# First layer: the order of the loads and of the column groups at the start

## The diff under test

The rotary tables of layer 0 are loaded and scaled in two halves of 512 positions. The load of slab 1 is issued behind the first halves and ahead of x's second half; x's second half follows in four transfers of two chunks each, with a semaphore each, and then the second halves of the tables. In the item list the four v tiles that stood between the eight groups on the first half and those on the second half are gone; v tiles are spread one by one behind the groups of the next two blocks (four in each instead of two). The squares of x's second half on GpSimd are spread over groups 5, 6 and 7, and its whole application stands behind group 7, ahead of the first group on that half.

```diff
     vs = [("v", l, s, t) for s in range(2) for t in range(8)]
-    nv = [2, 2, 2, 2, 2, 2, 0, 4] if l else [0, 4, 2, 2, 2, 2, 0, 4]
+    nv = [2, 2, 2, 2, 2, 2, 0, 4] if l else [0, 0, 4, 4, 2, 2, 0, 4]
...
                 groups.append(items)
-                if l == 0 and b == 1:
-                    if n == 3:
-                        groups += [[v] for v in here]
-                elif here and (n >= 1 or len(here) > 3):
+                if here and (n >= 1 or len(here) > 3):
                     groups.append([here.pop(0)])
...
-    extra = {5: [("nsa", l, 0, c, 1) for c in range(8)]}
-    extra[7] = [("nsq", l, 0, 1, c) for c in range(8)] + [("nrs", l, 0, 1), ("ntw", l, 0, 0, 1)]
+    extra = {i: [("nsa", l, 0, c, 1) for c in cs] for i, cs in ((5, (0, 1, 2)), (6, (3, 4, 5)), (7, (6, 7)))}
+    extra[6].append(("tabx", l, 1))
+    extra[7] += [("nsq", l, 0, 1, c) for c in range(8)] + [("nrs", l, 0, 1), ("ntw", l, 0, 0, 1), ("ntw", l, 0, 1, 1)]
     for c in range(8):
-        here = extra.setdefault(8 + c // 2, [])
-        here += ([("ntw", l, 0, c + 1, 1)] if c < 7 else []) + [("nap", l, 0, c, 1)]
+        extra[7] += ([("ntw", l, 0, c, 1)] if c > 1 else []) + [("nap", l, 0, c, 1)]
...
                     if n == 5:
-                        e.dma_start(out=tab[0], in_=cos_d).then_inc(tab_first, 16)
-                        e.dma_start(out=tab[1], in_=sin_d).then_inc(tab_first, 16)
-                        e.dma_start(out=xT[:, :, half(1)], in_=x_d[:, :, half(1)]).then_inc(x_ld[1], 16)
+                        e.dma_start(out=tab[0][:, half(0)], in_=cos_d[:, half(0)]).then_inc(tab_first[0], 16)
+                        e.dma_start(out=tab[1][:, half(0)], in_=sin_d[:, half(0)]).then_inc(tab_first[0], 16)
+                    if n == 6:
+                        for i in range(4):
+                            e.dma_start(out=xT[:, 2 * i:2 * i + 2, half(1)], in_=x_d[:, 2 * i:2 * i + 2, half(1)]) \
+                                .then_inc(x_ld[1 + i], 16)
+                        e.dma_start(out=tab[0][:, half(1)], in_=cos_d[:, half(1)]).then_inc(tab_first[1], 16)
+                        e.dma_start(out=tab[1][:, half(1)], in_=sin_d[:, half(1)]).then_inc(tab_first[1], 16)
                     b = slab_buf[it[1:]]
                     e.dma_start(out=slabs[b][:], in_=src_of[it[1]][it[2], it[3]]).then_inc(slab_ld[b], 16)
...
-                    if c == 0:
-                        e.wait_ge(x_ld[1], 16)
+                    if c % 2 == 0:
+                        e.wait_ge(x_ld[1 + c // 2], 16)
...
-                    e.wait_ge(tab_ld if n else tab_first, 32)
+                    e.wait_ge(tab_ld if i else tab_first[hf], 32)
```

More of the change, by code:

```diff
@@ L181, in mlp_order @@
     elif l + 1 < DEPTH:
-        out += [("tab", l + 1), ("tabx", l + 1)]
+        out += [("tab", l + 1), ("tabx", l + 1, 0), ("tabx", l + 1, 1)]
     for g, (m, hf) in enumerate(F2_ORDER):
@@ L210, in whole_order @@
         out += ([("ntw", 0, 0, c, 0)] if c > 1 else []) + [("nap", 0, 0, c, 0)]
-    out.append(("tabx", 0))
+    out.append(("tabx", 0, 0))
     for l in range(DEPTH):
@@ L426, in build_program @@
         const_sp, const_pool, ones_set, scb_ok, small_ok = sem("const_sp"), sem("const_pool"), sem("ones_set"), sem("scb_ok"), sem("small_ok")
-        x_ld = [sem("x_ld0"), sem("x_ld1")]
+        x_ld = [sem("x_ld0")] + [sem("x_ld1%d" % i) for i in range(4)]
         slab_ld = [sem("slab_ld%d" % i) for i in range(NS)]
@@ L432, in build_program @@
         att_ld, ones_ok, tab_ld, tab_ok = sem("att_ld"), sem("ones_ok"), sem("tab_ld"), sem("tab_ok")
-        tab_first = sem("tab_first")
+        tab_first = [sem("tab_first0"), sem("tab_first1")]
         lam_p, lam_mm, lam_e = sem("lam_p"), sem("lam_mm"), sem("lam_e")
@@ L1074, in dve_program @@
                 elif kind == "tabx":
-                    i = it[1] // 2
-                    e.wait_ge(tab_ld if n else tab_first, 32)
+                    l, hf = it[1:]
+                    i = l // 2
+                    e.wait_ge(tab_ld if i else tab_first[hf], 32)
                     for j in range(2):
-                        e.tensor_scalar(tab[2 + j], tab[j], qkg[:, 4 + 2 * j + i:5 + 2 * j + i], None, op0=ALU.mult) \
-                            .then_inc(tab_ok, 1)
-                        e.tensor_scalar(tab[j], tab[j], qkg[:, 2 * j + i:2 * j + i + 1], None, op0=ALU.mult) \
+                        e.tensor_scalar(tab[2 + j][:, half(hf)], tab[j][:, half(hf)],
+                                        qkg[:, 4 + 2 * j + i:5 + 2 * j + i], None, op0=ALU.mult).then_inc(tab_ok, 1)
+                        e.tensor_scalar(tab[j][:, half(hf)], tab[j][:, half(hf)],
+                                        qkg[:, 2 * j + i:2 * j + i + 1], None, op0=ALU.mult) \
                             ._wait_ge(tab_ok, 4 * n + 2 * j + 1).then_inc(tab_ok, 1)
@@ L1090, in dve_program @@
                     r = diff_nth(it)
-                    if r % 32 == 0:
-                        e.wait_ge(tab_ok, 4 * (l // 2 + 1))
+                    if r % 32 in (0, 8):
+                        e.wait_ge(tab_ok, 8 * (l // 2) + (8 if l or r % 32 else 4))
                     if r >= 2:
```

## The program it belongs to

```python
hs = rms_norm(ys, norm_mix_g[l]) * (1 + ms[1]) + ms[0]      # ms: adaLN from c @ w_ada
q, k, v = jnp.split(h @ w_qkv, 3, axis=-1)
q = rms_norm(q.reshape(B, T, DIFF_HEADS, 2, DIFF_DK), q_g)
k = rms_norm(k.reshape(B, T, DIFF_HEADS, 2, DIFF_DK), k_g)
qs = rope_2d(qs, ang_row, ang_col)                          # x1*cos - x2*sin, x2*cos + x1*sin
kls = rope_2d(kls, ang_row, ang_col)
new_dk.append(kp), new_dv.append(vp)                        # k and v are outputs too
```

## The kernel as it stood

| | |
|---|---|
| time before, median of 3 runs | 2072.01 us |
| profiled execution, span of its slowest core (7) | 2067.9 us |
| spans of the eight cores | 2056.3 to 2067.9 us |
| TensorE busy over the span | 1902.6 us (92%) |
| ScalarE busy | 1131.3 us (55%) |
| VectorE busy | 961.6 us (47%) |
| GpSimd busy | 311.8 us (15%) |
| DMA mean | 114 GB/s |
| TensorE busy, 60 to 70 us | 0.56 of 10 us |
| DMA busy share, 50 to 70 us | 0.99 to 1.01 |
| TensorE busy, 100 to 140 us | 40.00 of 40 us |

### Its profile

One profiled execution on the slowest core, in us unless ns is written; L12 is line 12 of the kernel. 1 busy time (PEld: TensorE's weight loads), 2 busy tenths in 40 slices (PEclk: granted clock), 3 DMA queues, 4 the chain that ended last, 5 costly groups with the idle time before them and its releaser, 6 DMA issues.

```text
span 2067.9 us, 36342 instructions; the slowest of 8 cores (2056.3 to 2067.9 us)
## 1 busy us (share of the span) xinstructions
PE 1902.6 (92%) x13052; PEld 936.4 (45%) x13052; DVE 961.6 (47%) x1461; ACT 1131.3 (55%) x1660; POOL 311.8 (15%) x423
## 2 busy tenths in 40 slices
PE   2799999999989878999989899999999896799999
PEld 1345665444434334444434466644444343344444
DVE  1685556532243366533257655564312335664311
ACT  2678996532046697531057799953302678963200
POOL 1443111000024300000024311100000350000000
PEclk8899999999999899999999999999999999999999
DMA  9587554385455751385454665536733657324451
GB/s 184 131 176 172 102 101 81 63 145 100 82 102 129 179 202 63 68 145 94 82 102 113 166 134 103 103 59 113 125 70 67 137 158 212 121 42 82 87 111 48
DMA packets 53768, 235.37 MB, mean 114 GB/s; under 512 B 9952, under 2 KB 10080, under 8 KB 31072
## 3 DMA queue, kind: packets, MB, share of 16 engines
q0 software_dynamic: 27824, 160.53, 43.5%
q1 hardware_dynamic: 25776, 72.51, 9.9%
HBM read 350.55 MB, written 37.75 MB: 188 GB/s over the span
## 4 chain that ended last, share of the span: by engine, by line
PE 69%; ACT 13%; issue 6%; DVE 6%; DMA 6%; POOL 0%; DVEq 0%; ACTq 0%; SPq 0%; POOLq 0%
PE ps L900 21%; PE ps L886 21%; PE ps L701 8%; ACT work L985 7%; PE ps L874 5%; PE ps L764 4%; PE ps L708 4%; PE ps L746 2%; DMA slab<-w_qk 2%; DMA nv<-vst 1%; ACT work L1003 1%; DMA nk<-work 1%; DMA slab<-w_ada 1%; PE ps L670 1%; DVE vst L1188 1%
## 5 line engine op out<-in xcount | busy, mean ns | idle before, releaser
L886 PE MATMUL ps<-hT,slab 128*128 128x512 bf16 x2048 | 446.5, 379 | 2.8 <-ACT hT L944 2.8
L900 PE MATMUL ps<-work,slab 128*128 128x512 bf16 x2048 | 443.2, 379 | 0.0
L985 ACT ACTIVATE work<-ps 128x1024 bf16<-128x1024 f32 x320 | 304.7, 1023 | 24.8 <-PE ps L746 23.4
L900 PEld LDWEIGHTS ps<-work,slab 128*128 128x128 bf16 x2048 | 200.4, 98 | 241.6
L886 PEld LDWEIGHTS ps<-hT,slab 128*128 128x128 bf16 x2048 | 199.4, 98 | 242.6 <-issue 4.6
L701 PE MATMUL ps<-hT,slab 128*128 128x512 bf16 x1024 | 255.3, 391 | 35.8 <-ACT hT L944 25.4
L764 PE MATMUL ps<-work 128*128 128x129 bf16 x2560 | 205.6, 223 | 1.0 <-DVE rsn_osb L1143 0.5
L1210 DVE SCALAR_TENSOR_TENSOR xT_sb<-ps,modT,xT_sb 128x512 f32<-128x512 f32 x64 | 48.1, 751 | 303.9 <-PE ps L900 303.9
L933 ACT ACTIVATE sqs<-xT_sb 128x512 bf16<-128x512 f32 x70 | 44.1, 630 | 257.7 <-DVE xT_sb L1210 225.9
L764 PEld LDWEIGHTS ps<-work 128*128 128x128 bf16 x2560 | 148.8, 98 | 74.0 <-issue 66.7
L701 PEld LDWEIGHTS ps<-hT,slab 128*128 128x128 bf16 x1024 | 101.9, 100 | 167.4 <-issue 55.1
(11 more groups left out here) (131 smaller groups left out, 2124.2 us busy)
## 6 DMA issues: line engine op xcount, KB each, us to landing
slab<-w_fc POOLq DMA_DIRECT2D x64, 1024.0 KB, 8.7
slab<-w_ada POOLq DMA_DIRECT2D x48, 1024.0 KB, 9.5
slab<-w_qk POOLq DMA_DIRECT2D x16, 1024.0 KB, 10.6
nk<-work SPq DMA_DIRECT2D x64, 256.0 KB, 3.1
nv<-vst SPq DMA_DIRECT2D x64, 256.0 KB, 3.2
tabs<-bias SPq DMA_DIRECT2D x16, 1024.0 KB, 7.9
hT<-bias SPq DMA_DIRECT2D x16, 1024.0 KB, 6.2
slab<-w_v POOLq DMA_DIRECT2D x8, 1024.0 KB, 9.4
```

The costliest lines, as they stand in the source:

```text
L886: ins = e.matmul(bank(n % 4), slab(it)[:, kc * 512 + (f % 4) * 128:kc * 512 + (f % 4) * 128 + 128], h3[:, kc, half(hf)], start=kc == 0, st ...
L900: ins = e.matmul(bank(g % 4), slab(it)[:, kc * 128:(kc + 1) * 128], h1T[:, kc, half(hf)], start=kc == 0, stop=kc == 31)
L985: e.activation(out=PT[n % 160 % 6], in_=ps[:, 1024 * (n % 2):1024 * (n % 2) + 1024], func=AF.Exp, scale=0.125)._wait_ge(sd_mm, n + 1).then ...
```

## On the chip

The edit cost 0.89% of the run time.

The changed kernel takes 2091.2 us (median of 4 runs, 2089.66 to 2092.09), beside 2072.6 us for the kernel before in the same job. The ratio is 1.0089, with a 95% interval from 1.0073 to 1.0105: 0.9% slower, about 18.6 us. The profiled execution has spans of 2076.1 to 2089.4 us over the cores, against 2056.3 to 2067.9 us before.

A forecast was written before the change was run, and what follows sets the result against it. Layer 0's start was taken as bound by what arrives. The first second-half group ending near 85 us, plus 6.9 us of v tiles, gave 92 against 96.7: 4 to 5 us gained, so 2066.8 us, range 2062.5 to 2071.5.

The forecast's parts named there:

- step 4: After layer 0's start: nothing changes behind 170 us and TensorE is 92% busy, so the early gain mostly lasts.
- Step 1: Start of layer 0: the second column slab lands near 60 us instead of 69.2, closing TensorE's 10.08 us standstill.
- Step 2: Layer 0's projection: the four v tiles, now behind the first second-half group, cost 6.9 us, making 92 against 96.7.
- that argument for the k stores: Near 64 to 73 us: the third k group waits for a staging buffer, as earlier stores take 14.5 us to land.
- the strongest way to the other side: Layer 0: late second-half tables, longer store waits and bunched v stores, together 10 us against the gain, would give 2077 us.
- Step 3: Layer 0's projection: after the k-store wait and unhidden normalisation, the first group on x's second half ends near 85 us.

## Afterwards

### Why the prediction was wrong

The forecast was 2066.8 us, 5 us faster, with 2062.5 to 2071.5 as its range and 8% for slower; measured were 2091.2 us, 0.9% slower.

**The main cause.** Four v tiles (a v tile is 8 matmuls for 128 tokens by 512 columns of v) of layer 0's projection stood ahead of the groups on x's second half, and the change put them among these groups, four in each of two blocks instead of two. Putting them back and leaving all else changed took 2075.3 us, 14.7 us better by the ratios; moving them in the kernel before, with the loads of tables, x and second column slab untouched, took 2091.5 us. The move costs in two places, told apart at the middle of the projection, where the first column group on x's second half is through. From there to the end of the projection it costs about 10 us: on the mean of the cores that stretch took 15.8 us longer than before with the tiles moved (the 6.9 us of TensorE's work on them not counted), and 5.5 us longer with them back. A v tile goes through one of two staging buffers, whose last store must have landed. With a tile every 3.9 us, and the DMA engines busy with a weight slab and the cached keys and values, the three stores waited for on core 7 took 12.4, 7.1 and 18.1 us to land, and ScalarE, which works in order, stood 15.2 to 19.9 us (by core) for such stores; before it was at most 0.5 us. With the same stores issued but not waited for, the loss fell from 18.6 to 10.6 us, so the waits are worth about 8 us. Ahead of the middle it costs another 4.7 us of the traces' time, as nothing is left to run on TensorE while x's second half is normalised. The other 3.7 us, still lost with the tiles back, go with longer waits for k stores (step 4).

**Step 1, the second column slab, loaded ahead of x's second half, lands near 60 us and TensorE's gap of 10 us closes: right.** The fifth column group started at 60.65 us without a gap.

**Step 2, "the four v tiles now lie behind it and cost 4 x 1.73 = 6.9 us": this step failed.** It priced a v tile by TensorE's time alone; the tiles' later place cost about 10 us more behind the middle. A v tile also holds a staging buffer for as long as its store takes, and that was on view in the kernel before: the k stores issued near 61 us took 14.5 us (median of two), and a v store issued near 127 us took 12.3 us (DMA issues of the kernel before on core 7, 126 to 129 us):

```profile
nv<-vst SPq DMA_DIRECT2D x1, 256.0 KB, 12.3
```

With two buffers and 12 us for a landing, one tile can pass each 6 us at most (an estimate from these rows), and the change asks for one each 3.9 us. I used just that argument for the k stores and not for the v stores, 40 us later. The sentence on the strongest way to the other side named bunched v stores, but as one of three parts of 10 us together, without a price of its own.

**Step 3, the first column group on x's second half ends near 85 us: missed by 8 us (93.4 on core 7).** VectorE had to wait for a k store as predicted, and went on at 74.25 us; the prediction said about 73, where its own terms, 60.6 and 14.5 us, add up to 75.1. But I had the squares of x's second half ready by then. On GpSimd the last five stood behind casts of two k results (75.01 and 81.03 us), so the sums ended at 84.4 us and the first application started at 86.4 (forecast: near 78). With the v tiles back, moving the squares ahead of the casts brought the middle 4.2 us sooner and the kernel's end about 3 us. So the squares account for about half of the miss; no run takes the rest apart.

**Step 4, "what is gained early should mostly last to the end": it did not.** With the v tiles back and the squares ahead, the middle of the projection came 4.1 us sooner than before, and the end of it 0.5 us later: VectorE waited 4.1 to 10.6 us for k stores on the way, against 0.5 to 4.7 before. From 100 to 140 us TensorE had been busy 40.00 of 40 us before, but on core 7 the DMA engines' busy share was 0.95 there too, so the landing of stores was close behind it. On core 7 the k store issued at about 110 us took 10.2 us to land before and 13.8 us with the v tiles back; the corresponding one, issued at about 105 us, took 12.5 us with the squares ahead as well. That more k-store waiting goes with the lost time is read from the traces; no run took it away, so that it is the whole of it is argued, not shown. Why the k stores land later there, though the items behind the middle stand in the order of before, stays open.

The Trainium skill, "DMA: Bandwidth & Descriptors", section "Issuing engines are not separate DMA queues", says that DMAs started by different engines run on the same 16 DMA engines and interleave. The trace agrees: stores from SyncE's queue landed in 2.0 us with nothing beside them (DMA busy share 0.26, in the kernel before) and in 12 us with GpSimd's loads there (share 1.17, in the changed kernel). Its section "Queues, rings and completion order" has each DMA engine take turns between its queues, a packet at a time. The order of the packets no run here shows; from 112 to 124 us on core 7 the packets of GpSimd's queue took a share of 74.8% and those of SyncE's 54.3%, both under way at once.

### What to carry to other kernels

An item that is moved into a busy stretch is to be priced by every resource that it holds, not by its engine time: for a tile that leaves through N staging buffers, the pace is bounded by N over the landing time of a store at that moment, and that time is read from the DMA issues of the stretch, where here it was six times the idle one (12 us against 2.0). Work that stands in a stretch with idle DMA engines may be there for its stores; before such a filler is moved, look at what its outputs land beside. And on an engine that walks a list in order, work that is ready goes ahead of work that waits for another engine.

### What the runs showed that was not expected

A v store of 256 KB took 2.0 us to land with nothing beside it, and up to 18.1 us beside two slab loads. In the changed kernel the load of the second v slab took 14.8 to 19.0 us, and 9.2 to 11.2 us with 1 MB of cache loads moved 20 us ahead. A change in the number of groups in the list moved those cache loads 8 us later, which the change did not intend, and so next to that slab (106.87 and 112.59 us on core 7, before 98.70 and 109.22).

Each stop of TensorE also cost afterwards: after the stop of 8.48 us the next eight matmuls took 3.62 us instead of 1.89. On core 7 the changed kernel takes 17.1 us longer than before from the middle of the projection to the first softmax exponential (193.56 - 93.39, less 172.69 - 96.53, less 6.9 for four v tiles): 11.9 us are the two stops, and most of the rest, about 5 us, slow matmuls behind them and at 94 us. The stage behind the second stop (stretch, its length, busy us of TensorE, its weight loads, VectorE, ScalarE and GpSimd, then the granted clock, DMA busy share and GB/s):

```profile
152.00:157.00 5.00, 4.97 (x12) 1.82 (x13) 4.44 (x8) 4.21 (x8) 2.38 (x3) 0.50 0.28 105
```

The granted clock was 0.50 there and 0.51 from 84 to 96 us, and 0.99 again from 157 to 165 us. This fits the Trainium skill, "TensorE: Matmul & The Clock Gate", section "What's actually happening", which has two levels of the clock, 1.2 and 2.4 GHz.
